# Hybrid GLA/SSD layer: the sums of w_out's quarters are spread over later norms, and the finish of an output row goes ahead of the next product's add

## The edit

Three edits. In the GLA step `SUMS_AT` (the ninth) GpSimd makes three of the first slice's five sums after the first norm factor and the other two after the second; the second slice's five sums move from behind the third norm factor to behind the fourth. ScalarE's store of the first slice's sums and its load of the second slice move by three slots of the same step, from 4 and 5 to 7 and 8. In the projection VectorE now finishes the row blocks 8 to 15 ahead of the add of the product of that step, as it did for the row blocks 0 to 7, and no longer behind it.

```diff
--- before.py
+++ after.py
@@ -480,7 +480,7 @@
                     if n > 0:
                         rstd_of((n - 1) * TB)
                     if n == SUMS_AT:
-                        for i in range(5):
+                        for i in range(3):
                             out_sum(0, i)
                     if n + 1 < NB:
                         x_rstds(n + 1)
@@ -491,8 +491,8 @@
                         for t in range(1, TB):
                             rstd_of((n - 1) * TB + t)
                             if n == SUMS_AT:
-                                for i in ((), (0, 1, 2, 3, 4), ())[t - 1]:
-                                    out_sum(1, i)
+                                for i in ((3, 4), (), (0, 1, 2, 3, 4))[t - 1]:
+                                    out_sum(t // 2, i)
                             elif SUMS_AT < n < SUMS_AT + KT - 1:
                                 for i in ((0, 1, 2), (3, 4), ())[t - 1]:
                                     out_sum(n - SUMS_AT + 1, i)
@@ -692,9 +692,9 @@
                             exps(n)
                         if n == GATE_AT and i >= 3 and i < 3 + KT:
                             load_gate(i - 3)
-                        if n == SUMS_AT and i == 4:
+                        if n == SUMS_AT and i == 7:
                             store_sums(0)
-                        if n == SUMS_AT and i == 5:
+                        if n == SUMS_AT and i == 8:
                             load_quarters(1)
                         if SUMS_AT < n < SUMS_AT + KT - 1 and i == 2:
                             load_quarters(n - SUMS_AT + 1)
@@ -2162,16 +2162,13 @@
             for j in range(IN_TAIL, N + 1):
                 if j + 2 < N:
                     a_low(j + 2)
-                for m in range(NB2):
+                for m in range(len(rows)):
                     if square_at[m] + 1 == j:
                         finish(m)
                 for v in W_AT.get(j, ()):
                     w_low(v)
                 if j < N:
                     add(j)
-                for m in range(NB2, len(rows)):
-                    if square_at[m] + 1 == j:
-                        finish(m)
 
         def tensor(pe):
             for j in range(IN_TAIL, N):
```

## The program it belongs to

```python
h    = rms_norm(x, pre_norm_w) * (1.0 + scale) + shift
proj = h @ w_in                       # q, k, v, g, gate code, z, xBC, dt
o = rms_norm(gla_chunked(q, k, v, log_a)) * silu(g)          # 4 heads, DK 128, DV 256
y = rms_norm((ssd_chunked(...) + d_skip * xs) * silu(z))     # 16 heads in 2 groups
mixed = concatenate([o, y]) @ w_out   # (2048, 2048) @ (2048, 1024), float32
out   = x + gate * rms_norm(mixed, post_norm_w)              # (1, 2048, 1024)
```

## Baseline

| | |
|---|---|
| time, median of 3 runs | 1697.76 us (1697.0 to 1698.41) |
| the profiled execution: time, span | 1697.0 us, 1695.2 us |
| mean granted clock of TensorE | 0.988 |
| busy: PE, PEld, DVE, ACT, POOL | 1620.3, 1395.5, 1040.8, 841.0, 398.2 us |
| chain that ended last: PE | 18% of the span, of it 17% at L2191 |

### Its profile

One profiled execution on the slowest core, in us unless ns is written; L12 is line 12 of the kernel. 1 busy time (PEld: TensorE's weight loads), 2 busy tenths in 40 slices (PEclk: granted clock), 3 DMA queues, 4 the chain that ended last, 5 costly groups with the idle time before them and its releaser, 6 DMA issues. The chain is left out here.

```text
span 1695.2 us, 27489 instructions
## 1 busy us (share of the span) xinstructions
PE 1620.3 (96%) x10022; PEld 1395.5 (82%) x10022; DVE 1040.8 (61%) x1752; ACT 841.0 (50%) x1496; POOL 398.2 (23%) x449
## 2 busy tenths in 40 slices
PE   5899999999999999998999998999999999999997
PEld 5688888888888888887888887888888878888886
DVE  3543554465444554446677777876777754775986
ACT  5555555545544554454554555655545554234332
POOL 5000000010422222200232222222322220351523
PEclk9999999999999999998999999999999999999999
DMA  9423252254433533344122224322221327675886
GB/s 279 168 88 113 81 182 70 74 167 135 144 132 127 184 125 126 128 121 137 60 104 75 69 74 143 118 82 78 104 74 70 104 74 236 210 257 174 297 274 198
DMA packets 131359, 231.16 MB, mean 136 GB/s; under 512 B 9907, under 2 KB 81859, under 8 KB 126134
## 3 DMA queue, kind: packets, MB, share of 16 engines
q1 hardware_dynamic: 121830, 189.71, 34.9%
q10 hardware_dynamic: 8592, 39.85, 6.4%
q0 software_dynamic: 832, 0.22, 0.2%
HBM read 177.05 MB, written 52.70 MB: 136 GB/s over the span
## 5 line engine op out<-in xcount | busy, mean ns | idle before, releaser
L1131 PE MATMUL ps<-hl,w 128*128 128x512 f32 x1488 | 373.0, 399 | 0.1
L1131 PEld LDWEIGHTS ps<-hl,w 128*128 128x128 f32 x1488 | 273.9, 188 | 56.4 <-issue 1.4
L1805 PE MATMUL ps<-hl,w 128*128 128x256 f32 x2304 | 295.7, 289 | 5.0 <-PEq L302 5.0
L1805 PEld LDWEIGHTS ps<-hl,w 128*128 128x128 f32 x2304 | 283.6, 194 | 13.1 <-issue 13.1
L1137 PE MATMUL ps<-w,hl 128*128 128x256 f32 x1536 | 202.0, 288 | 3.8 <-DVE w L830 3.8
L1137 PEld LDWEIGHTS ps<-w,hl 128*128 128x128 f32 x1536 | 191.7, 192 | 6.5 <-DVE w L830 4.2
L1684 DVE SCALAR_TENSOR_TENSOR c_acc<-c_before,conv_col,c_acc 128x256 f32<-128x256 f32 x288 | 161.5, 562 | 47.4 <-ACT c_acc L1552 40.4
L1809 PE MATMUL ps<-hl 128*128 128x512 f32 x768 | 178.5, 391 | 0.0
L1809 PEld LDWEIGHTS ps<-hl 128*128 128x128 f32 x768 | 143.0, 188 | 29.1
L2191 PE MATMUL ps<-w,hl 128*128 128x512 f32 x720 | 164.2, 389 | 0.1
L2191 PEld LDWEIGHTS ps<-w,hl 128*128 128x128 f32 x720 | 135.0, 188 | 28.4 <-issue 0.5
(11 more groups left out here) (247 smaller groups left out, 2615.1 us busy)
## 6 DMA issues: line engine op xcount, KB each, us to landing
x_sb<-h SPq DMA_DIRECT2D x52, 512.0 KB, 3.9
w_raw<-in_w_in SPq DMA_DIRECT2D x42, 512.0 KB, 4.3
c_ac<-step_sums ACTq DMA_DIRECT2D x16, 1024.0 KB, 4.6
d_a_raw<-mixed_in SPq DMA_DIRECT2D x29, 512.0 KB, 4.0
c_h_raw<-h SPq DMA_DIRECT2D x56, 256.0 KB, 2.8
d_a_raw<-mixed_in SPq DMA_DIRECT2D x11, 1024.0 KB, 5.2
w_sums<-late ACTq DMA_DIRECT2D x8, 1280.0 KB
w_raw<-w_sums SPq DMA_DIRECT2D x40, 256.0 KB, 3.8
```

The costliest lines, as they stand in the source:

```text
L1131: mm = pe.matmul(ps[:, PROJ + u % 2, :], w[:, u, k, a, :], hl[:, par, k, b, :], start=(k == 0 and i == 0), stop=(k == KT - 1 and i == 2))
L1805: mm = pe.matmul(ps[:, PROJ + u % 2, 0:B2], w[:, u, k, a, :], hl[:, par, k, b, :], start=(k == 0 and i == 0), stop=(k == KT - 1 and i == 2))
```

## Measured

The kernel now needs 0.59% more time.

| | before | after |
|---|---|---|
| time, median of 4 runs | 1698.01 us (1697.0 to 1698.41) | 1709.02 us (1707.39 to 1709.47) |
| ratio after / before | | 1.0059, interval 1.0047 to 1.0072 |
| span of the profiled execution | 1695.2 us | 1708.0 us |
| mean granted clock of TensorE | 0.988 | 0.983 |
| busy: PE, DVE, POOL | 1620.3, 1040.8, 398.2 us | 1625.9, 1053.3, 388.7 us |

Sixteen more executions of the changed kernel, with none of the kernel before beside them, took 1705.53 to 1711.06 us, median 1707.75.

A forecast was written before the change was run, and what follows sets the result against it. TensorE was taken to set the time almost everywhere, VectorE and ScalarE following. The last stage's 5.0 - 1.0 = +3.9 us and the head-group stage's +0.2 us net led to 1701.8 us, range 1698.0 to 1704.2.

The forecast's parts named there:

- the finish ahead of the add makes VectorE's chain slip: Last stage: period about 6.45 us against 5.44 for products 49 to 53, 1.0 us back at the end, +3.9 us.
- TensorE would not notice the slip: Last stage: TensorE itself should lose nothing, as its operands are still 2 us early.
- the five sums of the second slice, moved behind the fourth norm factor, would cost 0.2 us net: Head-group stage: less norm delay against vector operations stretched 0.6 to 0.9 us beside sums; +0.2 net, -0.9 to +2.
- the third norm factor of the step, no longer behind five sums, would come 0.94 us earlier for TensorE: Head-group stage: five sums of 7.71 us no longer delay a norm; that 0.94 us delay reaches TensorE's 1.32 us wait.
- ScalarE might block on the later store: Head-group stage: ScalarE may block on the later store; no size of its own, counted within the +0.2 us net.

## Review

### Why the prediction missed the sums' cost and got the finish right

The change has two parts, a move of GpSimd's sums in the GLA stage and a move of the finish of eight blocks of output rows ahead of the next add. Forecast was 1701.8 us, with 3.9 us more for the finish and 0.2 us more for the sums (from 1697.8 us the two terms make 1701.9); measured were 1709.0 us against 1698.0, and 1706.7 against 1698.3 in a second comparison. The finish accounts for 3.6 us of the loss and the moved sums for 4.4 to 4.9, measured apart, and the forecast had next to nothing for the sums.

- **That the finish ahead of the add makes VectorE's chain slip by 1.0 us for each of five products, with 1.0 us given back at the very end: right.** The add came every 6.45 us against 5.44, the last add about 4.8 us behind TensorE (5.0 forecast), and from TensorE's last matmul to the end it took 3.75 us more. With this part alone the kernel took 1702.0 us against 1698.4. The reason was shown: with the high half made ahead of the square, and so out of the loop of add, square, high half, low half, finish, the adds came every 5.44 us again, the part behind TensorE was 1.05 us shorter than before, and the kernel took 1697.1 us.
- **That TensorE would not notice the slip: right.** From 1640 us to TensorE's last matmul, where the reordered finishes run, its matmuls kept their distance from those of the kernel before to 0.01 us, in both profiles of the changed kernel and in all others.
- **That the five sums of the second slice, moved behind the fourth norm factor, would cost 0.2 us net, between -0.9 and +2: wrong, and this is the miss.** The mechanism was named (vector operations beside sums are stretched, and they feed TensorE's wait for their last result, dec), but it was not summed: the forecast's own 0.6 to 0.9 us for each, over the four operations in a row, less the 0.94 us that it gave back, is already 1.5 to 2.7 us. The operations in a row beside the sums took 2.12, 1.77, 1.75 and 1.74 us instead of 1.23 and three times 0.68: 0.89 + 1.09 + 1.07 + 1.06 = 4.1 us. The norm that the sums no longer delay gives back 0.9 (with the sums shortened the wait fell from 1.32 to 0.43 us). So the wait grew by 3.2 us, from 1.32 to 4.56. With the second slice's sums moved and nothing else the kernel took 1703.5 us against 1698.6; with the second slice's sums cut to 8 of 512 columns and all else as changed, the wait was 0.43 us and the time 1701.5. GpSimd's sums beside VectorE's operations are the main cause of the loss that was not forecast.
- **What the prediction left out: TensorE's clock behind the longer wait.** Behind the idle stretch the granted clock fell to its lower level, 1.2 GHz, for 3.4 us (in a second execution the granted clock was 0.50 from 470 to 474 us and 0.81 in the 4 us behind, and the step cost 6.2 us), and the 12 matmuls there took 4.30 us instead of 3.00. The wait's growth of 3.2 us, 1.6 us of half clock, 1.3 of them in those 12 matmuls, and 0.2 us ahead of the wait make the 5.1 us of that step. The 1.32 us of idle before the change had cost no clock, and with the second slice's sums shortened the granted clock stayed at 1.00 from 460 to 478 us.
- **That the third norm factor of the step, no longer behind five sums, would come 0.94 us earlier for TensorE: right in size (0.89 us, measured with the sums shortened)**, but the same vector chain became slower by more than four times as much, and with the sums shortened the stretch from 452 to 511 us was shorter by only 0.25 us, because of the next point.
- **That ScalarE might block on the later store: right, and small.** ScalarE idled 1.36 us for the store, the split of the next operand came later, and TensorE's matmuls behind it came 0.1 to 0.2 us later (0.6 us with the sums shortened, where ScalarE idled 1.70 us; nothing where store and load stood at their old place).

The forecast's range ended at 1704.2 us. The two parts make 8.0 us, measured apart, and 8.4 us together (interval 6.6 to 11.2); the first comparison's 11.0 us has 2 to 3 us more. That the parts are independent fits this, but is not shown. The executions differ by that much in code that is the same: in one profile the changed kernel was 1.3 us late before the change begins to act, and 2.7 us between 511 us and TensorE's last matmul, where the granted clock was 0.79 from 760 to 800 us, against 0.83 before, and 0.91 from 1040 to 1080, against 0.96. That is some 7 us more at the lower clock (40 x 0.04 x 2 and 40 x 0.05 x 2), worth up to 3.6 us. In the other profile this stretch was later by 2.8 us, and 1.85 of them came near 1635 us, ahead of the reordered finishes: a low-half subtraction of VectorE that began 0.14 us behind a GpSimd sum took 3.34 us instead of 1.22, and TensorE waited 1.52 us for it. In the other kernels the stretch was later by 0.3 to 1.8 us; why both profiles of the changed kernel lie above that, by chance or through the change, stays open.

The Trainium skill, "SBUF — State Buffer", section "Who interferes with whom", says that a VectorE instruction with two SBUF inputs contends with a GpSimd instruction that reads SBUF, that the ports which they share are an exclusive lock, and that the order of issue decides who blocks. The trace agrees: all four stretched operations have two SBUF inputs, as have the sums, and their starts are one sum apart (1.7 us against 1.62), while an operation of VectorE with an input from PSUM kept its 0.48 us beside a sum of the kernel before. It agrees on the order, too: in the kernel before a low-half subtraction that started together with a sum kept its 1.23 us, and that sum took 2.38 us instead of 1.29. By that rule the cost could have been read ahead, as an estimate: an operation that starts while a sum runs waits for what is left of it, at most 1.3 us, and here each lost 0.9 to 1.1.

The Trainium skill, "TensorE: Matmul & The Clock Gate", section "What's actually happening", says that TensorE's clock is halved when it was idle and comes back when it is busy. The granted clock of 0.62 behind the wait of 4.56 us, and of 1.00 in the 4 us behind that, agree with it; an idle stretch of 1.32 us was not followed by a fall.

### What to carry to other kernels

Before GpSimd work is moved, list the VectorE operations that will run beside it: where both read two SBUF operands, add to each VectorE operation up to the length of a GpSimd operation (0.9 to 1.1 us each here, beside sums of 1.3 us), and ask whether they lead to a wait of the bounding engine. Where a follower engine does its work "for the next product" in program order, write down the loop of dependences with its starts and compare it with the bounding engine's period: idle time of an engine (VectorE had 1.2 us in each 5.44 here) does not say that an operation may be put earlier, and taking one operation of another engine out of the loop (the high half ahead of the square) can matter more than the order itself. A wait of TensorE that grows to several us should be priced with the half clock behind it, 1.5 to 2.8 us in four profiles here.

### What the hardware showed that was not expected

The stretching works both ways, and who pays more depends on who is first: in the changed kernel four VectorE operations that began while a sum ran lost 4.1 us, and the five sums 1.5 us (8.12 us in all, where the sums alone take 1.29 us each). In the kernel before a VectorE operation that began together with a sum lost nothing, and the sum took 2.38 us; the 7.71 us of its five sums have that loss in them. And a short operation suffers as well: GpSimd's epsilon step on one column took 1.26 us beside VectorE's 1024 columns and 0.22 us alone.
